# The last tile of the second feed-forward stage in two token halves, with norm, residual and stores by halves

### What is the reference?

```python
def rmsnorm(x, g):
    xf = x.astype(jnp.float32)
    y = xf * lax.rsqrt(jnp.mean(xf * xf, axis=-1, keepdims=True) + EPS)
    return (y * g.astype(jnp.float32)).astype(x.dtype)

def swiglu_half(x, g_pre, w_gate, w_up, w_down, g_post):   # x (520, 1024), w_down (2816, 1024)
    h = rmsnorm(x, g_pre)
    y = (jax.nn.silu(h @ w_gate) * (h @ w_up)) @ w_down
    return x + 0.5 * rmsnorm(y, g_post)
```

### What was edited?

In the stage that stores (the second feed-forward), PE's loop over tile pairs ends one pair earlier and the last pair is written out. The seventh tile is as before. The eighth makes all products of tokens 0 to 259 first, from both weight blocks, then those of tokens 260 to 519. The sum of the first seven tiles' squares and the first half's own sum are put after the fourth chunk of the second half's products. Square, copy, Ln, Exp, residual and store run once for each half, and ScalarE loads the Ln table again after the first half's Exp. In the first feed-forward stage the order of the work stays.

```diff
--- before.py
+++ after.py
@@ -217,11 +217,15 @@
                                      in1=h_high[:, k, :].bitcast(F32), op0=ALU.mult,
                                      op1=ALU.subtract).then_inc(h_low_done, 1)
 
-        def squares_total(pe, n):
+        def sums_begun(pe, n):
 
             pe.wait_ge(norm_sum, (n + 1) * KD - 1)
             for h in range(2):
                 pe.matmul(psum[:, 6 + h, 0:HT], ones[:, :], h_f[:, 0, h * HT:(h + 1) * HT], start=True, stop=False)
+
+        def squares_total(pe, n):
+
+            sums_begun(pe, n)
             square_sum(pe, KD - 1, n, 1, stop=True)
 
         def square_sum(pe, k, n, u, start=False, stop=False):
@@ -298,6 +302,59 @@
                     weighted_low(dve, h_high, h_low, v_pre, m0, k - 1)
             weighted_low(dve, h_high, h_low, v_pre, m0, KD - 1)
 
+        def half_products(pe, n, u, half, high, low, k0, start, stop, inc=0, norm_n=None):
+
+            pe.wait_ge(low_done, n + 1)
+            out, tok = psum[:, 2 + half, 0:HT], slice(half * HT, (half + 1) * HT)
+            for k in range(NKD):
+                if norm_n is not None and k == 4:
+                    sums_begun(pe, norm_n)
+                    half_total(pe, norm_n, 0)
+                s, e = start and k == 0, stop and k == NKD - 1
+                pe.matmul(out, w_high[:, u, k, :], high[:, k0 + k, tok], start=s, stop=False)
+                pe.matmul(out, w_high[:, u, k, :], low[:, k0 + k, tok], start=False, stop=False)
+                mm = pe.matmul(out, w_low[:, u, k, :], high[:, k0 + k, tok], start=False, stop=e)
+            if inc:
+                mm.then_inc(block_used, inc)
+
+        def half_total(pe, n, half):
+
+            pe.wait_ge(norm_sq, (n + 1) * KD + half)
+            tok = slice(half * HT, (half + 1) * HT)
+            pe.matmul(psum[:, 6 + half, 0:HT], ones[:, :], sq[:, 1, tok], start=False, stop=True).then_inc(norm_sum, 1)
+
+        def half_square(act, y, n, half, blocks):
+
+            tok = slice(half * HT, (half + 1) * HT)
+            act.wait_ge(block_used, blocks + half)
+            if half == 0:
+                act.wait_ge(norm_sum, (n + 1) * KD - 2)
+            act.activation(sq[:, 1, tok], psum[:, 2 + half, 0:HT], ACT.Square).then_inc(norm_sq, 1)
+            act.activation(y[:, KD - 1, tok], psum[:, 2 + half, 0:HT], ACT.Copy).then_inc(y_copied, 1)
+
+        def half_factor(act, n, half):
+
+            tok = slice(half * HT, (half + 1) * HT)
+            act.wait_ge(norm_sum, (n + 1) * KD + half)
+            act.activation(root[:, tok], psum[:, 6 + half, 0:HT], ACT.Ln, bias=eps_col[:, 0:1],
+                           scale=1.0 / D).then_inc(norm_root, 1)
+            act.wait_ge(norm_root, n + 1 + half)
+            act.activation(factor[:, tok], root[:, tok], ACT.Exp, scale=-0.5).then_inc(norm_rec, 1)
+
+        def half_residual(dve, y, vcol, weight, n, r0, half):
+
+            tok = slice(half * HT, (half + 1) * HT)
+            dve.wait_ge(norm_rec, n + 1 + half)
+            for k in range(KD):
+                r = r0 + half * KD + k
+                if k >= 2:
+                    dve.wait_ge(x_new, r - 1)
+                dve.scalar_tensor_tensor(out=res_tmp[:, k % 2, tok], in0=y[:, k, tok], scalar=vecs[:, vcol + k:vcol + k + 1],
+                                         in1=factor[:, tok], op0=ALU.mult, op1=ALU.mult).then_inc(res_scaled, 1)
+                dve.wait_ge(res_scaled, r + 1)
+                dve.scalar_tensor_tensor(out=x[:, k, tok], in0=res_tmp[:, k % 2, tok], scalar=weight, in1=x[:, k, tok],
+                                         op0=ALU.mult, op1=ALU.add).then_inc(x_new, 1)
+
         gate_scaled = sem("gate_scaled")
         gate_silu = sem("gate_silu_done")
         gate_late = sem("gate_late_factor")
@@ -340,10 +397,12 @@
                     if which == 0:
                         load_first(sp, a["w_proj"], nb + 2 * KD, KD)
                     if store:
-                        for k in range(KD):
-                            sp.wait_ge(x_new, r0 + k + 1)
-                            sp.dma_start(a["o_y"][:, k, :], x[:, k, :]).then_inc(s_out, 16)
-                        count["out"] += KD
+                        for half in range(2):
+                            tok = slice(half * HT, (half + 1) * HT)
+                            for k in range(KD):
+                                sp.wait_ge(x_new, r0 + half * KD + k + 1)
+                                sp.dma_start(a["o_y"][:, k, tok], x[:, k, tok]).then_inc(s_out, 16)
+                        count["out"] += 2 * KD
                         sp.wait_ge(s_out, 16 * count["out"])
 
                 @block.gpsimd
@@ -404,6 +463,8 @@
                                 split_high(act, m * 2 + (nb + 2 * u + 3), 1, NKD)
                             elif which == 0:
                                 split_high(act, nb + 2 * KD, 0, KD)
+                            if tail and u == 1 and store:
+                                continue
                             act.wait_ge(block_used, m * 2 + (nb + 2 * u + 2))
                             if isinstance(m, int):
                                 dst = y[:, m + u, :]
@@ -419,7 +480,14 @@
                     with act.Fori(0, KD // 2 - 1) as i:
                         down(i * 2)
                     down(KD - 2, tail=True)
-                    factor_act(act, norm_n + 1)
+                    if store:
+                        for half in range(2):
+                            half_square(act, y, norm_n + 1, half, nb + 2 * KD)
+                            half_factor(act, norm_n + 1, half)
+                            if half == 0:
+                                act.preload_act_table(ACT.Ln)
+                    else:
+                        factor_act(act, norm_n + 1)
 
                 @block.vector
                 def _(dve):
@@ -486,10 +554,10 @@
                         split_low(dve, nb + 2 * KD + 1, 1, KD)
                         dve.wait_ge(y_copied, y0 + KD)
                     else:
-                        dve.wait_ge(y_copied, y0 + KD)
-                        for k in range(KD):
-                            residual(dve, y, v_post, 0.5, norm_n + 1, r0, k)
-                        dve.wait_ge(x_new, r0 + KD)
+                        for half in range(2):
+                            dve.wait_ge(y_copied, y0 + KD + half)
+                            half_residual(dve, y, v_post, 0.5, norm_n + 1, r0, half)
+                        dve.wait_ge(x_new, r0 + 2 * KD)
 
                 @block.tensor
                 def _(pe):
@@ -511,8 +579,8 @@
                     if which == 0:
                         pe.wait_ge(s_in, 16)
 
-                    def down(m, first=False):
-                        for u in range(2):
+                    def down(m, first=False, half=False):
+                        for u in range(1 if half else 2):
                             if not first:
 
                                 pe.wait_ge(y_copied, m + (y0 + u - 1))
@@ -524,9 +592,19 @@
                                 pe.wait_ge(hid_low, f0 + KF)
                             block_products(pe, m * 2 + (nb + 2 * u + 1), 1, range(NKD), u, a_high, a_low, NKD, False, True)
                     down(0, first=True)
-                    with pe.Fori(1, KD // 2) as i:
+                    with pe.Fori(1, KD // 2 - 1 if store else KD // 2) as i:
                         down(i * 2)
-                    squares_total(pe, norm_n + 1)
+                    if store:
+                        na = nb + 2 * KD - 2
+                        down(KD - 2, half=True)
+                        pe.wait_ge(y_copied, y0 + KD - 2)
+                        half_products(pe, na, 0, 0, a_high, a_low, 0, True, False)
+                        half_products(pe, na + 1, 1, 0, a_high, a_low, NKD, False, True, 2)
+                        half_products(pe, na, 0, 1, a_high, a_low, 0, True, False, norm_n=norm_n + 1)
+                        half_products(pe, na + 1, 1, 1, a_high, a_low, NKD, False, True, 1)
+                        half_total(pe, norm_n + 1, 1)
+                    else:
+                        squares_total(pe, norm_n + 1)
             count["block"] = nb + 2 * KD
             norms[0] += 2
             hcount[0] += KD
```

### What does the profiler show before the change?

One profiled execution on the slowest core, in us unless ns is written; L12 is line 12 of the kernel. 1 busy time (PEld: TensorE's weight loads), 2 busy tenths in 40 slices (PEclk: granted clock), 3 DMA queues, 4 the chain that ended last, 5 costly groups with the idle time before them and its releaser, 6 DMA issues. The chain is left out here.

```text
span 1545.4 us, 31061 instructions
## 1 busy us (share of the span) xinstructions
PE 1478.3 (96%) x12484; PEld 1361.3 (88%) x12484; DVE 665.7 (43%) x1000; ACT 490.0 (32%) x717; POOL 211.1 (14%) x200
## 2 busy tenths in 40 slices
PE   7999999999898999999998999979989999999995
PEld 7999999999787888877876877769979999999995
DVE  5333334222545765234466543346354334333223
ACT  5222222222521345221134333342353222222221
POOL 0111111000261000323100320021001111110000
PEclk9999999999999999999999999989999999999998
DMA  4222222222559988999997567836213222223221
GB/s 156 95 88 89 95 94 98 95 94 83 181 180 394 328 282 280 366 332 337 377 323 255 192 218 259 288 122 234 83 42 107 82 95 95 83 99 102 88 92 55
DMA packets 111955, 268.77 MB, mean 174 GB/s; under 512 B 15417, under 2 KB 15930, under 8 KB 111106
## 3 DMA queue, kind: packets, MB, share of 16 engines
q1 hardware_dynamic: 105602, 244.25, 46.0%
q0 software_dynamic: 6272, 23.34, 4.2%
HBM read 253.29 MB, written 14.26 MB: 173 GB/s over the span
## 5 line engine op out<-in xcount | busy, mean ns | idle before, releaser
L127 ACT ACTIVATE w_high<-w_raw 128x1024 fp32r<-128x1024 f32 (+1 forms) x180 | 200.8, 1116 | 727.1 <-PE psum L152 680.2
L131 DVE TENSOR_TENSOR w_low<-w_raw,w_high 128x1024 fp32r<-128x1024 f32 (+1 forms) x180 | 233.2, 1296 | 458.9 <-ACT w_high L127 457.6
L148 PE MATMUL psum<-h_high,w_high 128*128 128x260 f32 x1344 | 270.5, 282 | 1.8 <-DVE w_low L131 1.8
L152 PE MATMUL psum<-h_high,w_low 128*128 128x260 f32 x1344 | 270.9, 283 | 0.0
L150 PE MATMUL psum<-h_low,w_high 128*128 128x260 f32 x1344 | 270.4, 283 | 0.0
L148 PEld LDWEIGHTS psum<-h_high,w_high 128*128 128x128 f32 x1344 | 207.2, 188 | 2.4 <-DVE w_low L131 2.4
L152 PEld LDWEIGHTS psum<-h_high,w_low 128*128 128x128 f32 x1344 | 207.2, 188 | 0.0
L150 PEld LDWEIGHTS psum<-h_low,w_high 128*128 128x128 f32 x1344 | 206.6, 188 | 0.0
L356 POOL TENSOR_TENSOR silu<-silu,factor 128x520 f32<-128x520 f32 x44 | 79.1, 1798 | 510.0 <-ACT silu L374 510.0
L148 PE MATMUL psum<-a_high,w_high 128*128 128x260 f32 x704 | 141.9, 283 | 0.0
L152 PE MATMUL psum<-a_high,w_low 128*128 128x260 f32 x704 | 141.5, 282 | 0.0
(11 more groups left out here) (340 smaller groups left out, 1927.2 us busy)
## 6 DMA issues: line engine op xcount, KB each, us to landing
kv_ring<-in_cache_k SPq DMA_DIRECT2D x256, 256.0 KB
kv_ring<-in_cache_v SPq DMA_DIRECT2D x256, 256.0 KB
w_raw<-in_w_gu SPq DMA_DIRECT2D x88, 512.0 KB
w_raw<-in_w_dn SPq DMA_DIRECT2D x32, 704.0 KB
w_raw<-in_w_proj SPq DMA_DIRECT2D x44, 512.0 KB
spill<-h_f POOLq DMA_DIRECT2D x20, 260.0 KB
gates<-spill POOLq DMA_DIRECT2D x16, 260.0 KB, 4.3
w_raw<-in_w_merge SPq DMA_DIRECT2D x8, 512.0 KB
```

What stands on the lines that cost most here:

```text
L127: act.activation(w_high[:, u, 0:nk, :], w_raw[:, u, 0:nk, :], ACT.Copy).then_inc(high_done, 1)
L131: dve.tensor_tensor(w_low[:, u, 0:nk, :], w_raw[:, u, 0:nk, :], w_high[:, u, 0:nk, :].bitcast(F32), ALU.subtract).then_inc(low_done, 1)
L148: pe.matmul(out[h], w_high[:, u, k, :], high[:, k0 + j, tok[h]], start=s, stop=False)
L152: mm = pe.matmul(out[h], w_low[:, u, k, :], high[:, k0 + j, tok[h]], start=False, stop=e)
```

### How fast was the old version?

| | before |
|---|---|
| time, median of 3 (lowest to highest) | 1545.62 us (1545.38 to 1546.15) |
| profiled execution: its own time, its span | 1547.39 us, 1545.4 us |
| PE, PEld (weight load) busy share of the span | 96%, 88% |
| DVE, ACT, POOL busy share | 43%, 32%, 14% |
| granted TensorE clock, mean of the span | 0.985 |
| stretch 1490 to 1512 us: PE, DVE, ACT busy | 22.00, 4.31, 4.51 us |
| stretch 1527 to 1546 us: PE, DVE, ACT busy | 1.82, 11.05, 3.71 us |
| store of one chunk, o_y (8 of 260 KB), issue to landing | 2.0 us |

### What happened to the run time?

New time over old: 0.9967, so close to no change.

The kernel took 1540.49 us with the change and 1545.57 us before, both medians of eight runs, in one set. Of each kernel's eight runs one took over 5130 us (5133.77 before, 5130.76 after); the medians count it, the ratio and its interval are of the other seven. The ratio is 0.9967, with a 95% interval of 0.9956 to 0.9978: 5.1 us less by the medians, 3.4 to 6.8 us by the interval. The time lies inside the range on record, 1539.6 to 1543.4 us.

The account below looks back on a forecast made before the run. TensorE was taken to bound the kernel up to the last tile, a serial chain after it. Products to 1528.3, chain 3.2, residual to 1538.4 and store 2.5 us end the span near 1540.9; predicted 1541.0 us, range 1539.6 to 1543.4.

Parts of the forecast that it names:

- a chain without overlap: Behind the last tile's products: sum of squares, Ln, table load, Exp, sixteen residual operations and last store, from 1526.98 to 1545.4 us.
- a loss from 66 matmuls in a row into one bank: Eighth tile: if each matmul waited out the former, 16 us more, for 1557 us; slower overall was given 0.07.
- The low part of the tile's second weight block: Eighth tile's first half: needed at about 1515.1 us, there at 1514.27 in the profile before.
- The first factor: First half's norm factor, its sums made inside the second half's products: ready near 1524 us, tile starting near 1511.1.
- a half residual of 6.9 us: Sixteen operations on half the tokens at 0.43 instead of 0.70 us each; first half done near 1531.0, hidden.
- The sums of squares moved in among the second half's products: Sums moved ahead of the products' end, 0.88 us and half of 0.97, push that end to 1528.3 us.
- Square, sum, Ln and Exp by halves: Chain behind the products, with the 1.28 us table load: 3.2 us instead of 4.6; residual starts near 1531.5.
- The last store: From residual's end to span's end: the same 2.5 us as before; smaller stores might win a few tenths.
- the forecast of 4.5 us for the end of the span: Residual ends at 1538.4 instead of 1542.9 us; with the store, the span ends near 1540.9, 4.5 us earlier.
- A second load of a ScalarE table: The second Ln load on ScalarE was said to lie off the path that sets the span's end.

### Why the prediction came out right, and which terms were off

The main cause of the gain: of the residual, which the end of the span used to wait for as a whole (11.33 us), only the second half of the tokens (7.00 us) still comes after the last products; the first half's 7.00 us run while TensorE makes the second half's products and its factor is worked out. That is 4.33 us, where the trace as a whole is 4.39 us shorter from the eighth tile's first matmul to its end; the other terms, +1.32, -1.09 and -0.29 us, all but cancel. It is shown by holding back the first half's residual until the second half's factor is there, with the rest of the change in place: the same stretch then took 36.9 us instead of 30.0, and the kernel 1548.12 us, more than before the change (ratio 1.0019, 1.0010 to 1.0029).

Point by point:

- TensorE was said to set the pace up to the last tile, and a chain without overlap the rest. Right: the products fill 15.84 of 15.84 us before, and 18.6 us follow them.
- The eighth tile's matmuls were said to cost the same in the new order, with a loss from 66 matmuls in a row into one bank as the strongest way to a slower kernel (1557 us). With the order of the products changed alone, the tile's products took 15.85 us and the kernel 1544.84 us, against 1544.89 us for the kernel before. There was no such loss.
- The low part of the tile's second weight block, which the first half now needs earlier, was said to come 0.8 us before it is needed. It was there at 1511.36, 0.67 us before the first matmul that needs it started at 1512.03, without a gap.
- The first factor was forecast some 13 us after the tile's first matmul, and a half residual of 6.9 us, done 0.5 us before the second factor. Measured: 13.2 us to the first operation, 7.00 us, and VectorE then waited 0.64 us. In one of the two kinds of operation, 520 elements take 0.70 us and 260 take 0.43: halving the tokens saves 0.27 us, so by these two sizes 0.16 us of each operation does not shrink. The Trainium skill, "VectorE: DVE Perf Modes", section "The TRN2 errata — SBUF-src ops pay a fixed extra latency per instruction", has many small tiles pay a fixed time each that one large tile pays once. The trace agrees: with the first half's residual held back, all 32 half operations, in a row, took 13.90 us, 2.57 more than the 16 whole ones before.
- The sums of squares moved in among the second half's products were priced at 1.36 us of TensorE; in the chain they took 0.88 and 0.44 us, and the square behind the products came 1.32 us later.
- Square, sum, Ln and Exp by halves, behind the products, were estimated at 3.2 us. This step missed: they took 3.49 (4.58 before). The parts that work on tokens shrank by less than half: square 0.60 to 0.40 us, sum 0.97 to 0.72, Ln 0.69 to 0.48, Exp 0.64 to 0.42; the table load stayed at 1.28. The sum shrank least: the same two matmuls added 0.44 us to the chain for the first half, right behind other matmuls, and 0.72 us for the second half, after TensorE had idled until the square was there. Before, the square (1527.02 to 1527.62) lay beside the sum of the first seven tiles' squares; now it is on the path.
- The last store was put in at 2.5 us as before. This step missed the other way: with half chunks the span ended 2.18 us after the last operation. The forecast had left a few tenths open for it; with the chunks stored whole again the stretch was 0.34 us longer, and the kernel took 1540.25 us.

The two misses, +0.3 and -0.3 us, cancel by luck, and so the forecast of 4.5 us for the end of the span lies beside a measured 4.39. The time forecast was 1541.0 us, the measured one 1540.49. The medians differ by 5.08 us and the traces by 4.39 where the change acts; the interval of the ratio (3.4 to 6.8 us) holds both, and what the 0.7 us are stays open. The spans of the two profiled executions differ by more, 7.3 us, of which 2.9 lie ahead of the eighth tile; there the one before had 2.1 us in which TensorE idled in the mixer, far ahead of the change.

### What carries over to other kernels?

A serial end (norm, residual, store) behind the last tile can be cut in two along an axis that the norm doesn't sum over, if the last tile's products are ordered by that axis as well. What is won is the first part's share of the end, as long as it fits beside the second part's products and the chain to its factor (here it ran 2.9 us past the products and VectorE still waited 0.64 us); what is lost is the fixed time of each extra instruction on the engine at the end, and whatever sums must move ahead of the products' end. Before building it, add up both: here 5.7 us shorter (4.33 in the residual, where half of the 11.33 us would have been 5.67, then 1.09 in the chain and 0.29 in the store) against 1.3 us longer for the sums.

### What did the runs show of the hardware that was not expected?

Two matmuls that sum the squares of one half added 0.44 us to the chain right behind other matmuls, and 0.72 us after TensorE had idled for 0.48 us.

A second load of a ScalarE table cost nothing, and that was forecast: at 1521.20 to 1522.48 it lies in a stretch in which ScalarE waited for TensorE until 1525.43. The load that stays on the path, between the second half's Ln and its Exp, took 1.28 us, and Exp started 1.31 us after Ln's end (1527.09 to 1528.40). The Trainium skill, "ScalarE: Activation LUTs", section "What ACT_TABLE_LOAD costs", puts a switch at about 2.66 us, 1.28 for the load and 1.38 for draining the engine. The load agrees with this trace; the drain does not show in it, and the measurement decides.

Stores of 130 KB landed 1.7 us after their issue and those of 260 KB 2.0 to 2.1 us: half the bytes save 0.3 to 0.4 us.
